# Block transposes on VectorE in a scan, and two tile sets instead of three in a convolution module

**Profile.** How to read it: one execution, slowest core, us unless ns; L and a number is a source line. 1 busy time by engine, 2 the same in 40 slices (tenths; PEclk the granted TensorE clock), 3 DMA queues, 4 the chain that set the end, 5 groups by cost and what they waited for, 6 DMA issues and landing times.

```text
span 4154.1 us, 66934 instructions
## 1 busy us (share of the span) xinstructions
PE 3043.1 (73%) x24540; PEld 1453.7 (35%) x24540; DVE 2752.7 (66%) x6932; ACT 1578.8 (38%) x4895; POOL 1494.3 (36%) x1307
## 2 busy tenths in 40 slices
PE   8988888878875555599865868887685676666555
PEld 5646875433321111144422524442341231232111
DVE  2756556776666676667867566887656786756764
ACT  3534222433332433345533344553432463322332
POOL 0000000444444444444434443444434444444443
PEclk9999999989987877799987989998897797887777
DMA  4165005999999999999999999999999999999998
GB/s 169 43 244 233 7 4 204 417 420 419 420 410 419 410 419 420 413 410 415 419 394 388 419 420 419 418 418 411 395 419 421 421 419 415 414 419 420 409 421 340
DMA packets 228421, 1507.64 MB, mean 363 GB/s; under 512 B 31086, under 2 KB 32073, under 8 KB 57601
## 3 DMA queue, kind: packets, MB, share of 16 engines
q0 software_dynamic: 185216, 1343.99, 78.4%
q1 hardware_dynamic: 42440, 159.26, 9.7%
q10 hardware_dynamic: 442, 0.12, 0.0%
HBM read 1500.17 MB, written 3.10 MB: 362 GB/s over the span
## 4 chain that ended last, share of the span: by engine, by line
DMA 45%; PE 20%; DVE 9%; ACT 5%; issue 3%; POOL 3%; SPq 0%; PEldq 0%; POOLq 0%; ACTq 0%; DVEq 0%
DMA t_ring<-in_peer_uv,t_eidx 43%; PE t_ps L2454 10%; DVE t_ring L1782 6%; PE t_ps L2332 3%; POOL t_ring L1644 3%; ACT t_dg L1973 1%; ACT t_wgt L1967 1%; PE t_ps L2351 1%; DMA t_wq<-in_cv_w_pw 1%; PE t_ps L2410 1%; PE t_ps L2380 1%; ACT t_wgt L1962 1%; PE t_ps L2196 1%; PE t_ps L2455 1%; DVE t_pair L1845 1%
## 5 line engine op out<-in xcount | busy, mean ns | idle before, releaser
L1644 POOL DMA_INDIRECT t_ring<-in_peer_uv,t_eidx x1280 | 1481.6, 1158 | 2278.6 <-PE t_ps L2457 1785.9
L2454 PE MATMUL t_ps<-t_ring,t_dg 64*64 64x512 f32 x2560 | 1562.6, 742 | 983.1 <-ACT t_dg L1973 950.6
L1782 DVE SCALAR_TENSOR_TENSOR t_ring<-t_ring,t_hring 128x1024 f32<-128x1024 f32 x1024 | 1255.3, 1226 | 759.4 <-DMA t_ring<-in_peer_uv,t_eidx 756.4
L2457 PE MATMUL t_ps<-t_ring,t_dg 64*64 64x512 f32 x2560 | 1580.0, 749 | 0.0
L2456 PE MATMUL t_ps<-t_ring,t_dg 64*64 64x512 f32 x2560 | 1579.6, 749 | 0.0
L2455 PE MATMUL t_ps<-t_ring,t_dg 64*64 64x512 f32 x2560 | 1579.3, 749 | 0.0
L2454 PEld LDWEIGHTS t_ps<-t_ring,t_dg 64*64 64x64 f32 x2560 | 344.3, 155 | 1981.4 <-issue 1952.0
L1962 ACT ACTIVATE t_wgt<-t_dots 128x2 f32<-128x2 f32 x640 | 130.2, 203 | 1899.7 <-DVE t_ring L1782 1899.1
L1973 ACT ACTIVATE t_dg<-t_eye,t_wgt 128x64 f32<-128x64 f32 x1280 | 376.6, 340 | 2.1 <-ACT t_wgt L1967 1.1
L2457 PEld LDWEIGHTS t_ps<-t_ring,t_dg 64*64 64x64 f32 x2560 | 345.0, 156 | 0.0
L2456 PEld LDWEIGHTS t_ps<-t_ring,t_dg 64*64 64x64 f32 x2560 | 344.9, 156 | 0.0
(11 more groups left out here) (390 smaller groups left out, 4413.6 us busy)
## 6 DMA issues: line engine op xcount, KB each, us to landing
ev_mod_place<-in_mod_w SPq DMA_DIRECT2D x40, 1024.0 KB, 9.5
t_wq<-in_peer_w_q SPq DMA_DIRECT2D x62, 512.0 KB, 8.0
t_ring<-in_peer_uv,t_eidx POOLq DMA_INDIRECT x1280, 13.6
t_wg<-in_cv_w_pw SPq DMA_DIRECT2D x32, 512.0 KB, 7.9
t_wq<-in_cv_w_pw SPq DMA_DIRECT2D x24, 512.0 KB, 8.0
fr_wring<-in_ab_w_in SPq DMA_DIRECT2D x21, 512.0 KB, 3.3
ev_mod_ring<-in_mod_w SPq DMA_DIRECT2D x8, 1024.0 KB, 18.1
t_wg<-in_peer_w_q SPq DMA_DIRECT2D x16, 512.0 KB, 8.3
```

The costliest lines, as they stand in the source:

```text
L1644: pool.indirect_dma_start(ring[:, place[n], :], None, table, bass.IndirectOffsetOnAxis(ap=eidx[:, s % 2, r:r + 1], axis=0)).then_inc(row_i ...
L1782: V.scalar_tensor_tensor(ring[:, place[n], 0:D], ring[:, place[n], 0:D], 1.0, h_of(j), ALU.mult, ALU.mult, accum_out=dots[:, j % 2, r:r + ...
L2454: nc.tensor.matmul(straight[low], diagonal[low], row[low, 0:512], **ends)
L2457: nc.tensor.matmul(crossed[low], diagonal[high], row[high, 512:D], **ends).then_inc(S["used"], 1)
```

**Old kernel.**

| | us |
|---|---|
| median of three runs | 4158.16 (4156.42 to 4160.08) |
| the profiled execution, its own time | 4155.91 |
| span of its trace | 4154.1 |
| busy: PE, PE weight load | 3043.1 (73%), 1453.7 (35%) |
| busy: VectorE (DVE) | 2752.7 (66%) |
| busy: ScalarE (ACT) | 1578.8 (38%) |
| busy: GpSimd (POOL) | 1494.3 (36%) |

**Computes.**

```python
def step(s, inp):
    r_t, w_t, kh_t, ka_t, kt_t, v_t = inp
    s = (s * w_t[:, :, None, :]
         - jnp.einsum('bhvk,bhk->bhv', s, kh_t)[..., None] * ka_t[:, :, None, :]
         + v_t[..., None] * kt_t[:, :, None, :])
    return s, jnp.einsum('bhvk,bhk->bhv', s, r_t)
```

```python
u = h @ w_pw1 + b_pw1
u = u[..., :D_CONV] * jax.nn.sigmoid(u[..., D_CONV:])
u = depthwise_conv(u, w_dw) + b_dw              # 31 taps, 1024 channels
u = jax.nn.silu(layernorm(u, ln_g, ln_b, LN_EPS))
y = u @ w_pw2 + b_pw2                           # 1024 x 1024

q = (xb @ w_q).reshape(BLOCK, PEER_HEADS, D_QUERY)      # w_q: 1024 x 2048
# scores against 2 x 128 keys, top 16 of the 256 sums, per head; then
act = jax.nn.gelu(jnp.einsum('thkd,td->thk', u_tab[eidx], xb), approximate=False)
y = jnp.einsum('thk,thkd->td', wgt, v_tab[eidx])        # 128 experts a token
```

**Modification.** Scan: the products that made transposed blocks on TensorE are gone up to the last level. VectorE's `transpose` swaps rows and columns inside each 32x32 block, which is a whole transpose for matrices whose non-zero blocks are 32x32 or smaller; only the last level makes its transposed 64x64 result on TensorE. The products' operands now all keep a head in its own half of the partitions.

```diff
 def values(g, i):                                  # TensorE
-    if fresh(i):
-        yield from heads(region(g, 5), None, (V(g, i), unit))
-    yield from heads(region(g, 4), va_done[g], (chunk(q1, g, i), chunk(k1, g, i)))
+    if fresh(i):
+        yield from heads(region(g, 5), va_done[g], (V(g, i), unit))
...
 def opened_fours(g, i):
     pe.wait_ge(square_set[g], i + 1)
-    beside(heads(region(g, 3), x_done[g], (at(M, g), at(IB, g)), o=1), heads(region(g, 1), x_done[g], (at(IB, g), at(M, g))))
+    beside(heads(region(g, 1), x_done[g], (at(IB, g), at(M, g))))
...
 def refine(g, i, l):
+    pe.wait_ge(xt_set[g], LEVELS * i + l)
     pe.wait_ge(m_set[g], (LEVELS - 1) * i + l)
     XT = at(XX[:, i % 2, :, 1], g)
-    turned = heads(region(g, 3), x_done[g], (at(M, g), XT), k=1, o=1)
-    if l == LEVELS - 1:
-        beside(turned)
+    if l < LEVELS - 1:
+        beside(heads(region(g, 1), x_done[g], (XT, at(M, g))))
     else:
-        beside(turned, heads(region(g, 1), x_done[g], (XT, at(M, g)), k=1))
+        if i:
+            pe.wait_ge(s_set[g], 2 * i - 1)
+        beside(heads(region(g, 3), x_done[g], (at(M, g), XT)))
...
 def values(g, i):                                  # VectorE
-    Vx.tensor_tensor(AA[:, i % 2, g, 0], region(g, 4), fourmask[:, 0, g]..., ALU.mult).then_inc(va_set[g], 1)
 def first_products(g, i):
     dve.wait_ge(ae_done[g], i + 1)
+    Vx.tensor_tensor(XB[:, g], region(g, 4), fourmask[:, g]..., ALU.mult).then_inc(xb_set[g], 1)
     Vx.tensor_tensor(AA[:, i % 2, g, 1], region(g, 4), mask(1, g), ALU.mult).then_inc(ae_set[g], 1)
-    Vx.tensor_tensor(XB[:, g], region(g, 4), fourmask[:, 1, g]..., ALU.mult).then_inc(xb_set[g], 1)
     Vx.tensor_tensor(ET[:, i % 2, g], region(g, 5), mask(4, g), ALU.mult).then_inc(ae_set[g], 1)
     dve.wait_ge(xb_set[g], i + 1)
+    Vx.transpose(flat(AA[:, i % 2, g, 0]), flat(XB[:, g]))
...
 def refined(g, i, l):
-    # l == 0 and 0 < l < LEVELS - 1: one copy of 128x512, X and its transpose from two regions
+    if l == 0:
+        Vx.tensor_copy(XX[:, i % 2, g, 0], region(g, 1)).then_inc(x_set[g], 1)
+    elif l < LEVELS - 1:
+        Vx.copy_predicated(XX[:, i % 2, g, 0], lmask[:, l + 1, 0, g]..., region(g, 1)).then_inc(x_set[g], 1)
...
+def turned(g, i, l):
+    dve.wait_ge(x_set[g], (LEVELS - 1) * i + l + 1)
+    Vx.transpose(flat(XX[:, i % 2, g, 1]), flat(XX[:, i % 2, g, 0])).then_inc(xt_set[g], 1)
...
     for g in range(G):
         refined(g, i, l)
+    if l < LEVELS - 1:
+        for g in range(G):
+            turned(g, i, l)
```

```diff
-PAIRS = ((0, 1), (2, 3), (4,))
-CONV_SLOT = (3, 5, 7)
-POST_SLOT = (4, 6, 8)
+SETS = ((0, 1), (2, 3, 4))
+CONV_SLOT = (3, 5)
+POST_SLOT = (4, 6)
...
-glu_tick = lambda g, b: (20, 22)[g] + 6 * b
-conv_tick = lambda p: (70, 72, 58)[p]
+glu_tick = lambda g, b: (20 + 6 * b, 22 + 11 * b // 2)[g]
+conv_tick = lambda p: (70, 64)[p]
+conv_step = lambda p, m: (m // 3, 2 * m // 5)[p]
...
-later = lambda p, e: (12, 4, 0)[p] * e
-query_tick = lambda p, b: (72 + 3 * b, 66 + 3 * b, 60 + 7 * b // 2)[p]
-ahead = lambda p: (12, 14, 14)[p]
+later = lambda p, e: (12, 4)[p] * e
+query_tick = lambda p, b: (72 + 3 * b, 70 + 3 * b if b < 6 else 88 + 5 * (b - 6))[p]
+ahead = lambda p: (12, 14)[p]
...
+class Overhang:
+    def run(self, tick):
+        self.side.run(tick + self.slot_length)
...
+if s == POST_SLOT[-1] + 1:
+    sides.append(Overhang(posts, PICKS))
 for p in pairs_at(POST_SLOT, s):
-    sides.append(Side(post(p)))
+    posts = Side(post(p))
+    sides.append(posts)
```

More of the change, by code:

```diff
@@ L1020, in phase_scan @@
         kT_set, m_set, w_set, u_set, y_set = (per_g(n) for n in ("kT_set", "m_set", "w_set", "u_set", "y_set"))
-        va_set, ae_set, bd_set, xb_set, ib_set, square_set, x_set, s_set = (per_g(n) for n in ("va_set", "ae_set", "bd_set", "xb_set", "ib_set", "square_set", "x_set", "s_set"))
+        ae_set, bd_set, xb_set, ib_set, square_set, x_set, xt_set, s_set = (per_g(n) for n in ("ae_set", "bd_set", "xb_set", "ib_set", "square_set", "x_set", "xt_set", "s_set"))
         LM, staging = parts.LM, parts.staging
@@ L1049, in _, with heads @@
             def _(pe):
-                def heads(out, done, *terms, k=0, o=0):
+                def heads(out, done, *terms):
                     for c in range(NCC):
                         for n, (l, m) in enumerate(terms):
-                            for e in range(2):
-                                rows = halves[e ^ k]
-                                last = nc.tensor.matmul(out[halves[e ^ o], c, :], l(rows, c), m(rows, c), start=(n == 0), stop=(n == len(terms) - 1))
+                            for rows in halves:
+                                last = nc.tensor.matmul(out[rows, c, :], l(rows, c), m(rows, c), start=(n == 0), stop=(n == len(terms) - 1))
                             if c == NCC - 1 and n == len(terms) - 1 and done is not None:
@@ L1101, in first_products @@
                 def first_products(g, i):
-                    pe.wait_ge(va_set[g], i + 1)
+                    pe.wait_ge(v_set, turned_by(i))
+                    if i:
+                        pe.wait_ge(w_set[g], i)
+                    if i == N_P + 1:
+                        pe.wait_ge(state_copied, G)
                     yield from products(g, i, k1, 2, ae_done[g])
@@ L1145, in weigh_state @@
                     if i == N_P:
-                        yield from heads(region(g, 5), None, (at(Sp, g), unit), o=1)
-                    yield from heads(region(g, 4), w_done[g], (chunk(q1, g, i), at(state(i), g)), (at(BD[:, i % 2, :, 0], g), V(g, i)), o=1)
+                        yield from heads(region(g, 5), None, (at(Sp, g), unit))
+                    yield from heads(region(g, 4), w_done[g], (chunk(q1, g, i), at(state(i), g)), (at(BD[:, i % 2, :, 0], g), V(g, i)))
                 def solve(g, i):
-                    pe.wait_ge(x_set[g], LEVELS * (i + 1))
+                    pe.wait_ge(xt_set[g], LEVELS * (i + 1))
                     pe.wait_ge(w_set[g], i + 1)
@@ L1446, in phase_trunk @@
         glu = sb("glu", [P, KD, CPAD], 132608)
-        cv = sb("pair", [P, 2, KD, P], 155008)
+        assert CONV_SLOT[-1] < POST_SLOT[-1]
+        cv = sb("set", [P, 3, KD, P], 155008)
         both = cv[:].rearrange("p t k c -> p k t c")
@@ L1456, in phase_trunk @@
         sub = cands[:, 1, :].rearrange("p (a n) -> p a n", a=2)
-        gate0 = [ring[:, 2, 0:D], hring[:, NT - 3, :]]
+        gate0 = [ring[:, 2, 0:D], hring[:, h_place(NT - 1), :]]
         nrows = [ring[:, 3, :].rearrange("p (a d) -> p a d", a=2), nrows1]
@@ L1460, in phase_trunk, with score_cols @@
         members_of = lambda g: (trio[:].rearrange("p t k c -> p k t c"), both)[g]
+        squares_of = lambda p: (sq, sq_late)[p]
+        queries_of = lambda p: (qT1, qT_late)[p]
+        deviations = lambda p: (sd, sd_late)[p][:, 0:len(SETS[p]) * P]
+        own_banks = lambda e: (2, 3, 1)[e]
+        def score_cols(p, b, e):
+            if p == 0:
+                return banks[:, 6 + b % 2, (2 + e) * P:(3 + e) * P]
+            return banks[:, 4 + b % 2, e * P:(e + 1) * P]
         ps = mem.enter_context(nc.psum_tensor("t_ps", [P, 4, D], F32))
@@ L1487, in h_of @@
                 return (h_context, h_latent)[j][:]
-            return hring[:, place_of(j), :]
+            if j >= NT + 3:
+                return h_late[:, j - NT - 3, :]
+            return hring[:, h_place(j), :]
         def scores_of(j):
@@ L1492, in scores_of @@
                 return (s_context, s_latent)[j]
-            return sring[:, place_of(j)]
+            return s_late if j == NT + 4 else sring[:, score_place(j)]
         at_slot = lambda s: [i for i in range(NT) if NORM_SLOT[i] == s]
-        pairs_at = lambda slots, s: [p for p in range(len(PAIRS)) if slots[p] == s]
+        pairs_at = lambda slots, s: [p for p in range(len(SETS)) if slots[p] == s]
         pairs_by = lambda slots, s: sum(at <= s for at in slots)
-        mixed_by = lambda s: sum(POST_SLOT[pair(i)] <= s for i in range(NT))
+        mixed_by = lambda s: sum(POST_SLOT[set_of(i)] <= s for i in range(NT))
         def windows(p, b, w):
[L1502 to L1507, removed]
+            a, step = glu_col(SETS[p][0]) + w, glu_col(SETS[p][1]) - glu_col(SETS[p][0])
+            E = len(SETS[p])
+            return glu[:, b, a:a + E * step].rearrange("p (t c) -> p t c", t=E)[:, :, 0:P]
+        tiles_of = lambda ap, p: ap[:, 0:len(SETS[p]) * P].rearrange("p (t c) -> p t c", c=P)
         groups_at = lambda s: [g for g in range(len(GROUPS)) if GLU_SLOT[g] == s]
@@ L1514, in phase_trunk @@
             for p in pairs_at(POST_SLOT, s):
-                for i in PAIRS[p]:
+                for i in SETS[p]:
                     NORMS["keys", i] = NT + len(NORMS)
@@ L1564, in context_loads @@
                         yield -1 if b < 6 else ctx_tick(b) - 10
+                        if b == 4:
+                            sp.wait_ge(S["head_scaled"], NCC + NT - 1)
```

(23 more changed lines are left out.)

92 lines of the change are left out of this document (45 added, 47 removed).

**Forecast.** The prediction took PE's pace, then partly VectorE's, to bound the scan and full DMA the trunk, both on the path to the end, so gains add: 4158 - 28 - 26 = 4104 us, range 4080 to 4130.

**Effect.** Run time went down by 0.67%.

| | before | changed |
|---|---|---|
| median, us | 4158.92 (4156.42 to 4160.08) | 4130.38 (4126.69 to 4135.02) |
| ratio, 95% interval | | 0.9933 [0.9921, 0.9946] |
| profiled execution, us | 4155.91 | 4132.02 |
| span of its trace | 4154.1 | 4130.2 |

The kernel became 28.5 us faster, 0.67%. By the interval of the ratio it is faster; 54 us had been forecast (28 in the scan, 26 in the trunk). The two traced executions differ by 23.9 us, and what follows accounts for those.

A forecast was written before the change was run, and what follows sets the result against it.

The forecast's parts named there:

- a scan shorter by 28 us: Scan: 2.8 us saved in each of ten chunks by dropping 40 small products per direction and chunk.
- tile sets worth 26: Trunk: one set less drops 12.6 MB of loads, 30 us, less 4 us for late gathers.
- PE's pace alone would give 48 us: Scan: dropping 160 of about 865 PE records saves 4.8 us a chunk if PE alone sets the pace.
- VectorE takes over the pace around the third and fourth levels: Scan: VectorE, already masking the next chunk's products there, sets the pace; no separate size given.
- the chain of product, copy, product and masked copy: Scan: with fewer products woven in, this dependent sequence shows more; no separate size given.
- the deduction from 48 to 28 us: Scan: gain lowered to 2.8 us a chunk for VectorE's pace and the more exposed chain.
- The price of the transpose: Scan: each of eight more 128x256 VectorE passes priced as the 413 ns addition, 3.3 us together.
- The dropped loads give 30 us: Trunk: 8 of 24 projection and 16 of 62 query loads go, 12.6 MB at the full DMA rate.
- I take off 4 us for gathers that come late: Trunk: the wide set puts three tiles' PE and DVE work into one stretch, costing 4 us.
- The slower outcome: Scan and trunk: transposes cost double, bursts hold the ring over 40 us: 4170 us; slower by over 0.2%, chance 0.02.

**Why the prediction missed.**

The prediction said 4104 us, in a range of 4080 to 4130, from a scan shorter by 28 us and tile sets worth 26. Measured were 4130.4 us, just above it. The direction was right. With the changed scan alone the kernel took 4142.0 us, 16.8 less than before (13.4 in the trace of the full change); the tile sets brought the other 11.6. Each part gave about half of its forecast.

Some words used below: the trunk is the stage after the scan, ten jobs (0 to 9) of 128 gathers each, whose rows go through a ring of eight places; the wide set is tiles 2, 3 and 4 of the convolution module, handled together by the change; the third set is tile 4 by itself, as before. A record is one instruction of PE in the trace, and each product of the scan has two.

**The main cause of the measured outcome.** Each part gave back a large share of its gain by something else that it did. In the scan 18% of PE's records were dropped, but those that stay now use two of the four 64x64 quarters of the array only: with all products of the old scan kept and just moved into their own halves, the kernel took 4178.6 us instead of 4158.8, so this alone costs 19.8 us. From there the changed scan took it to 4142.0, 36.6 us less, and 16.8 us are left of it. In the trunk the third set's 12.6 MB of weights fell away, and job 8, beside which nearly all of them had been loaded, became 30.5 us shorter; but job 6, beside the wide set's product with `w_pw2`, norms and queries, became 19.1 us longer, and job 5, beside its convolution, 3.8.

**"PE's pace alone would give 48 us."** This was the step that failed in the scan. The prediction took the 160 of 865 PE records that go from each chunk at the mean pace of 30 ns a record, as if each cost the same. They did not: dropping 1600 records, and moving the others into their own halves, brought 16.8 us net, 10.5 ns for each that went. The old kernel wove the products of a matrix and of its transpose side by side, one in the head's own half and one across; in the trace four such records start every 0.06 us. The changed kernel starts four every 0.12 us. At the step that opens the 4x4 blocks the two directions' products took 0.98 us before for 64 records and take 0.93 us now for 32: what was dropped there had been nearly free. The same 208 us of the scan have 6919 records before (30.1 ns each), 6035 in the changed kernel (34.5 ns each) and 6466 with the old products in their own halves (32.2 ns each). The Trainium skill, "TensorEngine Tiling (Array Packing)", Tiling Modes, says that different tiles can execute in parallel, and Tile-to-Partition Mapping lists four 64x64 tiles, one for each pair of an input half and an output half. By that page a product across the halves has a tile of its own beside one that stays; the trace agrees, with 0.06 against 0.12 us for four records.

**"VectorE takes over the pace around the third and fourth levels."** This, and that the chain of product, copy, product and masked copy would show more, was the deduction from 48 to 28 us. The first half was wrong: in the changed scan PE is busy 202 of 208 us and VectorE 116, and PE's idle time before VectorE's masked copies adds up to 3.4 us. The second half was partly right. With all old products in their own halves, PE's starts lie over 0.25 us apart for 4.3 of 208 us, in the changed kernel for 14.7, nearly always after a copy that PE waited for; by an estimate from these two traces that is about 11 us more over the scan, of the 20 taken off. What was left out of the sum is the 19.8 us for the lost quarters. With it the terms close by an estimate: 48 - 19.8 - 11 = 17 us, and 16.8 were measured. The price of the transpose was right: 419 ns measured, priced as an addition of 413. The Trainium skill, "VectorE: DVE Perf Modes", The three transpose paths, says that the engine transposes 32x32 blocks only. The last level's result is 64x64 and is still made on TensorE; the trace has its masked copies still, at line 1280 of the kernel.

**"The dropped loads give 30 us."** Right: 159.26 to 146.67 MB on their queue. Job 8, where 22 of the 24 had been, became 30.5 us shorter: 27.6 us for 11.6 MB at 420 GB/s, and the rest by a better rate.

**"I take off 4 us for gathers that come late."** This was the mis-sized term of the trunk: it measured 22.9 us over two jobs (19.1 and 3.8). PE's total in the stretch had been looked at, and not how closely the work lies in it. At 297 of 379 us PE looks as if it had room; yet it had no gap for 60 us while the product with `w_pw2` ran for three tiles, and right after that VectorE, which had stood 10.6 us at that product's end, had the mix and norm passes of three tiles, passes of 1.2 us between dot products of 1.2 us. The gathers' ring of eight places did not bridge that. DMA time lost against 420 GB/s in the two jobs rose from 9.4 to 30.8 us. In one run each, cutting four of VectorE's five passes for these tiles to 16 columns brought job 6 from 378.8 to 369.3 us, leaving out 7 of 8 blocks of one tile's product 369.1, and both together 364.8, against 359.7 with two tiles. So the burst on PE and VectorE's passes behind it cost together, and lightening either mends a part of what the other does. With nothing left out but the three tiles spread over more gathers, jobs 6 and 7 together were 6 us shorter in one trace; in the whole, 4125.5 us, a gain is not shown. The last 5 us of job 6 are bytes: it moves 149.9 MB with both left out and 149.6 in the changed kernel, against 147.5 before, mostly gathered rows that job 5 left to it. Job 5 lost some 7 us of DMA time beside the wide set's convolution, where PE is busy 88.5 of 90 us and the rate fell from 418 to 397 GB/s; its work was changed in no run, so that the convolution is the cause there is argued and not shown.

The slower outcome named in the prediction (transposes at twice their price, bursts of over 40 us) did not come in either of its parts.

**What to carry to other kernels.**

Before pricing products on TensorE by their number, look at which quarter of the array each one uses and what starts beside it: with 64x64 products the one of a pair that goes across the halves can be almost free (0.98 us for 64 records, 0.93 us for the 32 that stay), and removing it gains far less than its share. A change of operand layout that "only" aligns halves can cost as much as it saves, and it can be measured by itself, with the work kept.

When work was merged here to save transfers in a stage that DMA sets, the bytes came back at their full price; but look at what the merged work does to a few gathers' time, and not at busy shares of a whole stage. Two engines that were each busy most of the time in turn, the second waiting for the first, cost this ring of buffers 14 us in a job in which neither was busy for more than 80% of the time.

**What the runs showed of the hardware.**

The block transpose of 128x256 float32 on VectorE took 419 ns for the blocks of X and 430 ns for the first matrix, about as much as other passes of that size (an addition 413 before; 383 to 425 in the changed kernel).

PE's idle time in the scan before was put down to "issue": 24.5 us in 208. With the same products in two quarters only it was 0.5 us, and the kernel slower. The gaps went with the four-quarter bursts: PE ran through woven products at twice the pace, and then stood. What it stood for is not shown by any row. So those gaps need not be time that one can win by taking instructions away. The waits of PE in the scan, 416 to 624 us (us, times, longest), before, then with all products in their own halves, then in the changed kernel:

```profile
PE sc_ps L1056 <- issue: 24.5, 28, 2.0
```

```profile
PE sc_ps L1056 <- DVE ev_u L1276: 1.4, 7, 0.2
PE sc_ps L1056 <- issue: 0.5, 1, 0.5
```

```profile
PE sc_ps L1055 <- DVE ev_u L1278: 2.1, 7, 0.3
PE sc_ps L1055 <- DVE ev_u L1280: 1.3, 8, 0.2
PE sc_ps L1055 <- issue: 0.2, 1, 0.2
```
